# Narrow matmuls at three places, and sums, transposes and a table load moved, in a fused two-block transformer kernel

## What was changed

It adds `settle`: six matmuls with 32-column weights and the 256 columns of `uh`, into a bank that nothing then reads, behind the first product of three steps (the third of the gs/so steps, the seventh of up and the sixth of gt/u2). It moves `x_sum_ahead` from behind the last dn step to two tiles before that step's end, the gate stage's `x_sum` from tile 7 to tile 3, `z_sum` from the second half of a step to the first, the transposes of dt from step 5 to the second half of step 4, a table load from the last dn step but one to the last, and one weight split in up to the step's start. The second query sum goes to bank M0 as the others do.

```diff
-    SUM_AT = (3, 7)
+    NARROW, N_SETTLE = 32, 6
+    SETTLE_AT = {start_of["gs"] + 2: "M4", U0 + 6: "M1", G0 + 5: "M1"}
...
-        def Q_BANK(jq):
-            return ("M4", M4) if jq == 2 else ("M0", M0)
...
-                if n == D_LAST - 1 or (s.kind, s.j) in (("wo", 2), ("o2", 2)) and s.last:
+                if (s.kind, s.j) in (("wo", 2), ("dn", 3), ("o2", 2)) and s.last:
                     log_exp_table()
...
+            def settle(n):
+                name = SETTLE_AT[n]
+                take(name)
+                for _ in range(N_SETTLE):
+                    pe.matmul(BANK[name][0:NARROW, 0:T], w_hi[:, n % NHL, 0, 0:NARROW], uh[:, 0, :], start=True, stop=True)
...
                     for i in range(steps[n].kts):
+                        if n == D_LAST and nb == NB - 1 and i == KB - 2:
+                            x_sum_ahead()
                         product_part(n, nb, i)
+                        if n in SETTLE_AT and nb == 0 and i == 0:
+                            settle(n)
...
-                        if n in LATE and (m, b, i) == (n, 0, SUM_AT[LATE[n] // 2]):
+                        if n in LATE and (m, b, i) == (n, 0, 3):
                             x_sum(LATE_NORM[LATE[n] // 2])
...
-                    if nb == 1 and 2 <= n - Z0 < 10:
+                    if nb == 0 and 2 <= n - Z0 < 10:
                         z_sum(n - Z0 - 2)
...
-                        name, bank = Q_BANK(jq)
-                        take(name)
+                        take("M0")
...
-                    if n == 5 and nb == 0:
+                    if n == 4 and nb == 1:
                         pe.wait_ge(S("dt_t"), 1)
...
                 if s.kind == "dn" and s.j == 3 and s.last:
-                    x_sum_ahead()
                     x_sum(2)
                     keep_busy(7)
...
-                ... and n not in LATE and n not in (D_LAST, U0 + 2):
+                ... and n not in LATE and n != D_LAST:
                     split_lo(n + 2)
...
-                        if nb == 1 and n == 5:
+                        if nb == 0 and n == 5:
                             dve.wait_ge(S("dt_tr"), 1)
...
-                        if n == U0 + 2 and nb == NB - 1:
-                            split_lo(n + 2)
```

More of the change, by code:

```diff
@@ L960, in _ @@
                             act.wait_ge(S("qk_done"), NB * (jq - 1))
-                        inverse_root(qr, Q_BANK(jq)[1][:, :], HD, "qroot")
+                        inverse_root(qr, M0[:, :], HD, "qroot")
                     if X0 <= n and NB * (n - X0) + nb - 1 in range(32):
@@ L1326, in _ @@
                     if nb == 0 and n and steps[n - 1].kind in ("dq", "dk", "fq", "fk"):
+                        take("M0")
+                        pe.wait_ge(S("qsq"), NB * (jq + 1))
                         jq += 1
-                        name, bank = Q_BANK(jq)
-                        take(name)
-                        pe.wait_ge(S("qsq"), NB * jq)
-                        pe.matmul(bank[:, :], blk64[:, :], sq[:, 2:4, :].rearrange("p a b -> p (a b)"), start=True, stop=True)\
+                        pe.matmul(M0[:, :], blk64[:, :], sq[:, 2:4, :].rearrange("p a b -> p (a b)"), start=True, stop=True)\
                           .then_inc(S("qsum_done"), 1)
-                        free[name] = ("qsum_read", jq)
+                        free["M0"] = ("qsum_read", jq)
                     if split_late(n):
@@ L1546, in _ @@
                 s = steps[n]
-                if n + 2 < NS and not split_late(n) and s.kind != "xbc" and not adds_tokens(n) and n not in LATE and n not in (D_LAST, U0 + 2):
+                if n + 2 < NS and not split_late(n) and s.kind != "xbc" and not adds_tokens(n) and n not in LATE and n != D_LAST:
                     split_lo(n + 2)
@@ L1687, in _ @@
                         dve.wait_ge(S("qroot"), jq)
-                        ins = dve.scalar_tensor_tensor(qt, Q_BANK(jq)[1][:, :], HD * EPS, qr, ALU.add, ALU.mult)
+                        ins = dve.scalar_tensor_tensor(qt, M0[:, :], HD * EPS, qr, ALU.add, ALU.mult)
                         ins.then_inc(S("qsum_read"), 1)
```

## What the kernel has to compute

```python
# block 1
u  = rms_norm(x, ln1) * (1 + scale1) + shift1
gl, cb, cc, cx, z, xbc, dt = split(u @ w_in)
p_conv = (cb * causal_conv3(cc * cx)) @ w_conv_out
xs, bs, cs = split(silu(causal_conv4(xbc) + b))
y  = ssd_scan(xs * dt, dt * a, bs, cs) + d_skip * xs      # dt = softplus(dt + bias)
p_ssm  = group_rms(y * silu(z)) @ w_ssm_out
x += gate1 * ((sig(gl_conv) * p_conv + sig(gl_ssm) * p_ssm) @ w_o)
u2 = rms_norm(x, ln2) * (1 + scale2) + shift2
x += gate2 * (square(relu(u2 @ w_up)) @ w_down)
x  = rms_norm(x, final_norm)
# block 2
u  = rms_norm(x) * (1 + sc1) + sh1
fq, fk, fv, fg, dq, dk, dv = split(u @ w_in_2)            # q, k: rms per head
x += g1 * (concat(forget_attention, difference_attention) @ w_out_2)
h  = rms_norm(x) * (1 + sc2) + sh2
x += g2 * ((silu(h @ w_gate_2) * (h @ w_up_2)) @ w_down_2)
```

## Where the time went without the edit

| | |
|---|---|
| median of 3 executions | 929.21 us (923.45, 929.21, 930.02) |
| profiled execution, its own time | 923.45 us |
| its span in the profile | 921.6 us |
| PE busy | 891.5 us (97%), 7372 instructions |
| DVE, ACT, POOL busy | 677.8, 542.3, 294.9 us |
| products of the steps (L1143), in the chain that ended last | 58% |
| longest PE wait | 9.7 us, at the start, for squares of ACT |

### One profiled run, no edit

How to read it: one execution, slowest core, us unless ns; L and a number is a source line. 1 busy time by engine, 2 the same in 40 slices (tenths; PEclk the granted TensorE clock), 3 DMA queues, 4 the chain that set the end, 5 groups by cost and what they waited for, 6 DMA issues and landing times.

```text
span 921.6 us, 17795 instructions
## 1 busy us (share of the span) xinstructions
PE 891.5 (97%) x7372; PEld 858.9 (93%) x7372; DVE 677.8 (74%) x870; ACT 542.3 (59%) x840; POOL 294.9 (32%) x266
## 2 busy tenths in 40 slices
PE   5999999999999999999999999989999999999998
PEld 4898999999999999999999999968888989999998
DVE  5988997888686868768888777678895587755442
ACT  4567666556877864477565344557687674544431
POOL 5700003443467811176754111210003562112100
PEclk9999999999999999999999999998999999999999
DMA  9754546666676679853988887423243449754560
GB/s 365 293 213 169 192 174 240 229 229 229 229 295 232 259 268 319 299 180 137 330 303 298 303 297 278 158 92 138 92 138 108 167 142 343 268 206 175 175 225 24
DMA packets 36112, 203.02 MB, mean 220 GB/s; under 512 B 4928, under 2 KB 6080, under 8 KB 17216
## 3 DMA queue, kind: packets, MB, share of 16 engines
q1 hardware_dynamic: 36032, 201.89, 60.8%
HBM read 200.82 MB, written 1.05 MB: 219 GB/s over the span
## 4 chain that ended last, share of the span: by engine, by line
PE 64%; issue 13%; DVE 12%; ACT 5%; POOL 4%; DMA 1%; SPq 0%; POOLq 0%; ACTq 0%; DVEq 0%
PE acc L1143 58%; DVE w_lo L1393 2%; ACT w_hi L719 2%; DVE ada_w L1451 2%; DVE cv L1596 2%; POOL rt L616 1%; POOL ul L622 1%; DMA ada_w<-in_ada_tiles 1%; PE m L1216 1%; DVE qk L1697 1%; DVE fr L1417 1%; POOL maps L663 1%; PE acc L1108 1%; DVE maps L1691 1%; DVE rt L1692 1%
## 5 line engine op out<-in xcount | busy, mean ns | idle before, releaser
L1393 DVE TENSOR_TENSOR w_lo<-raw,w_hi 128x2048 fp32r<-128x2048 f32 x141 | 324.5, 2302 | 130.2 <-ACT w_hi L719 130.1
L1143 PE MATMUL acc<-uh,w_hi 128*128 128x256 f32 x1320 | 374.8, 284 | 4.7 <-DVE cv L1596 2.0
L1143 PE MATMUL acc<-ul,w_hi 128*128 128x256 f32 x1320 | 367.8, 279 | 0.0
L1143 PE MATMUL acc<-uh,w_lo 128*128 128x256 f32 x1320 | 367.6, 278 | 0.0
L719 ACT ACTIVATE w_hi<-raw 128x2048 fp32r<-128x2048 f32 x141 | 266.2, 1888 | 76.2 <-PE acc L1143 76.1
L1143 PEld LDWEIGHTS acc<-uh,w_hi 128*128 128x128 f32 x1320 | 250.1, 189 | 11.9 <-issue 6.6
L1143 PEld LDWEIGHTS acc<-ul,w_hi 128*128 128x128 f32 x1320 | 250.2, 190 | 0.4 <-issue 0.2
L1143 PEld LDWEIGHTS acc<-uh,w_lo 128*128 128x128 f32 x1320 | 249.7, 189 | 0.0
L1143 PE MATMUL acc<-hidh,w_hi 128*128 128x256 f32 x432 | 119.2, 276 | 0.0
L1143 PE MATMUL acc<-hidl,w_hi 128*128 128x256 f32 x432 | 119.2, 276 | 0.0
L1143 PE MATMUL acc<-hidh,w_lo 128*128 128x256 f32 x432 | 119.2, 276 | 0.0
(11 more groups left out here) (366 smaller groups left out, 1579.0 us busy)
## 6 DMA issues: line engine op xcount, KB each, us to landing
raw<-in_tiles SPq DMA_DIRECT2D x137, 1024.0 KB, 5.5
colw<-in_ada_cols SPq DMA_DIRECT2D x80, 512.0 KB, 5.4
ada_w<-in_ada_tiles SPq DMA_DIRECT2D x8, 1024.0 KB, 16.9
raw<-in_rest SPq DMA_DIRECT2D x4, 768.0 KB, 5.2
cact<-in_c_rows SPq DMA_DIRECT2D x2, 512.0 KB, 4.4
xT<-in_x SPq DMA_DIRECT2D x1, 1024.0 KB, 7.4
first_w<-in_tiles SPq DMA_DIRECT2D x1, 1024.0 KB, 16.9
out<-xT SPq DMA_DIRECT2D x8, 128.0 KB, 3.1
```

The source lines that it names most:

```text
L1143: ins = pe.matmul(o, l, r, start=(s.k == 0 and i == 0 and not j), stop=(s.last and i == s.kts - 1 and j == 2))
L1393: dve.tensor_tensor(lo, raw_of(n), hi.bitcast(F32), ALU.subtract).then_inc(S("lo_ready"), 1)
```

## Forecast, written ahead of the run

TensorE, busy for 97% of the span, was taken to set the time. From the fast execution, 923.5 + 2.0 + 1.7 - 0.6 - 0.5 = 926.1 us; the prediction was 926.5 us, range 919 to 933.

## Timing with the edit

The kernel now needs 0.57% more time.

The changed kernel takes 929.88 us in median (20 executions, 927.16 to 933.79), the kernel before 923.86 us beside it (20 executions, 920.21 to 936.15). The ratio is 1.0057, with a 95% interval of 1.0038 to 1.0078: slower by 0.6%. The profiled execution of after took 927.08 us.

The account below looks back on a forecast made before the run.

Parts of the forecast that it names:

- The z sums: z stage, sums moved to the first half of a step: should be hidden, with no time added.
- The early sum in the last down step: End of the down projection, sum moved ahead of the last two tiles: last residual and squares about 1.7 us later.
- The table load: Table load moved to the last down step: should be hidden, with no time added.
- The narrow matmuls: Six at each of three places: 18 x 0.113 = 2.0 us added, the places already at the closer spacing.
- a guess that they end the wider spacing: Narrow matmuls, as a fresh start, end long wider-spacing stretches more reliably; 1,500 matmuls at 4.4 ns make 6.6 us.
- The dt transposes: Transposes of dt moved forward: frees at most the 0.6 us TensorE wait on dta.
- The gate stage's sum: Gate stage, earlier sum of squares: frees perhaps 0.5 us of the 1.9 us wait on ul.
- The bank of the second query sum: Second query sum, bank changed: should be hidden, with no time added.
- The sum of 926.1 us: Whole kernel, from the fast execution: 923.5 + 2.0 + 1.7 - 0.6 - 0.5 = 926.1 us, against before's median 929.2.

## Review

### Why the prediction was wrong

**The main cause.** The change asks for three things before their inputs are there, and what stands behind them in TensorE's or VectorE's program starts only after them. The z sums, moved half a step forward, make TensorE stand for POOL's pair sums: 2.53 us, and the same 2.53 us with this move alone on the kernel before. The early sum in the last down step costs 1.99 us, and 1.9 us with this move alone. The weight split at the start of the third up step keeps VectorE from emptying accumulators: 1.49 us. The split was not moved alone; the two traces that have it moved show a loss there (1.49 and 3.1 us), the five other changed ones none. Together 6.0 us. With these three put back and the rest of the change kept, the kernel takes 922.12 us, 0.35% less than before (0.9965, 0.9932 to 0.9999), while the changed kernel is 0.57% slower: 0.9% lies between the two, some 8.5 us, with about 0.4% of uncertainty, in which 6.0 us has room. What more there is, if anything, stays open.

**The z sums, said to be hidden: the step that failed most.** The prediction put them at nothing and gave no reason; they had no wait in before. The slack had to be measured: the first pair sum that TensorE then waited for had ended 1.9 us ahead of its matmul, and the move was 2.8 us. The three waits come to 2.8 us and cost 2.5.

**The split in up, not priced at all.** The prediction has no term for this move, which is on VectorE. It cost 1.49 us, though it adds no work: VectorE waits 1.63 us for the weights that ScalarE rounds and then splits them for 2.29 us, with two finished products queued behind, and TensorE waits 2.3 us for their accumulators.

**The early sum in the last down step, 1.7 us.** Right in mechanism and near in size: 1.99 us in the traces of before and after. The table load, said to be hidden, was: the loss is 1.9 us with the table load left where it was.

**The narrow matmuls, 2.0 us, and a guess that they end the wider spacing.** The cost is right, 0.68 us for each group, and the guess held wherever it could be seen. Alone on the kernel before they made it 0.54% faster (0.9946, 0.9915 to 0.9977), and in that trace the products go from 117 to 113 ns apart across a group, as they do across one group of the changed kernel. Taken out of the changed kernel alone, they left it at 1.0085 times before (1.0043 to 1.0126), not clear of the 1.0057 with them, but with times from 927.12 to 941.08 us instead of 927.16 to 933.79. With the three moves put back, twelve times with the narrow matmuls lie between 921.29 and 923.35, ten without them between 919.01 and 935.35. Whether it is their narrowness that does it was not tried.

**The dt transposes, at most 0.6 us.** Mis-sized. Every kernel that has this move runs 1.4 to 1.5 us ahead of before at the ninth step and keeps it. The prediction counted one wait of TensorE, on dta. Behind that one, in the eighth step, a wait of 0.7 us on the convolution's VectorE work went too, and that step became 1.76 us shorter; 0.3 us were lost ahead of it, where TensorE now waits 1.2 us for the transposes' own input.

**The gate stage's sum, a gain of 0.5 us.** It came to 0.2: the first gate step lost 1.5 us, waiting 2.5 us for the running sum of squares, and the next steps got 1.7 back: the wait of 1.1 us there on the normalised data (ul) is gone.

**The bank of the second query sum, said to be hidden.** Right as far as the traces show, though that of after seems to have a gain of 3.2 us in the attention stage. From the first dq to the first fv product before took 92.27 us with three stretches of 3.4 us at half the granted clock, after 89.07 us with two. Three other kernels had no such stretch there, and with them the bank makes no difference: 88.34 us with the old one (the narrow matmuls alone added to before), 88.37 and 88.34 with the new one (the changed kernel with the three moves put back, and without its narrow matmuls). With two stretches the old bank took 90.62 us and the new one 89.07 and 89.40; where the stretches lie differs there, and what that is worth stays open.

**The sum's foot.** The sum of 926.1 us was built on one execution of 923.45 us, and the forecast of 926.5 us then set against 929.21 us, a median of three; so 2.6 us of added time was called a gain. Twenty executions of before gave 923.86 us. Against them the forecast is 2.6 us slower, the way that was measured, where 6.0 us came out. The sum itself lacked the two steps that were missed, 2.53 + 1.49 = 4.0 us; it had 0.3 us too little each for the last down step and the gate's sum, and it left out 0.9 us of the gain at dt: 926.1 + 4.0 + 0.6 - 0.9 = 929.8 us, where 929.88 was measured. That they agree so closely is chance: the execution of after whose trace gave these terms took 927.08 us, with an attention stage 3.2 us shorter than before's.

### What to carry to other kernels

No wait in the profile does not mean room: before a consumer is moved forward, measure how long ahead of it its producer ends, and compare that with the length of the move. In these traces what waited at the head of TensorE's or VectorE's program held up finished work behind it; a split or a sum goes behind what others want soon. And where times of one program scatter, lay the starts of the same matmuls of two traces side by side: a shift that grows by the same small amount at every step is a rate, one that jumps is a wait.

### What the runs showed of the hardware

The same stream of 256-column matmuls runs in one of two spacings at full granted clock (2.4 GHz): 113.3 ns (5.44 us for a step of 48) or 0.213 us a step more, 117.8 ns. Either holds for dozens of steps on end, over the whole last stage in one trace, and with the narrow matmuls the scatter shrinks: 921.98 to 926.37 us with them alone, where before's times beside them lie between 921.13 and 936.38. Six matmuls with 32-column weights ended the wider spacing at each of the three groups, in three kernels, that met it. It also ended without them: in the trace of before where two products started 180 ns apart (326.8 us), and again behind starts 245 and 221 ns apart (440.5 us); it had begun behind a wait of 0.32 us (434.9 us). So in these traces it begins and ends at interruptions of the row of products; what makes one of them start it and another end it, and whether a group of full matmuls would do as well, was not tried. The weight loads of the narrow ones differ, as the trace of the kernel with the narrow matmuls alone shows:

```profile
335.25 0.19 PEld L1145 LDWEIGHTS acc<-ysh,w_lo 128*128 128x128 f32 x1
335.37 0.68 PEld L1159 LDWEIGHTS m<-uh,w_hi 128*32 128x32 f32 x6
```

A narrow load has 108 ns (median of the line's 18), a full one 188, longer than the spacing.

The Trainium skill, "TensorE: Matmul & The Clock Gate", section "Back-to-back issue gap", puts the gap of a 256-column matmul by itself at 262 cycles, an estimate of 109.2 ns at 2.4 GHz, and says that in a stream of weight loads and matmuls both set the spacing. Both spacings measured here, 113.3 and 117.8 ns, are wider than that estimate; the measured ones decide.

In some executions the granted clock fell to half in the attention stage, and in others not, with TensorE about as busy. The windows of before, and then of the kernel with the narrow matmuls alone (us, busy of each engine, PEclk, DMA share, GB/s):

```profile
612.00:624.00 12.00, 8.47 (x59) 7.07 (x60) 10.28 (x16) 6.65 (x9) 0.00 (x0) 0.92 0.36 122
...
636.00:648.00 12.00, 10.22 (x58) 8.79 (x58) 10.88 (x29) 7.62 (x14) 0.55 (x1) 0.78 0.24 87
```

```profile
612.00:624.00 12.00, 7.91 (x61) 5.97 (x60) 9.58 (x12) 8.47 (x13) 0.00 (x0) 1.00 0.45 168
...
636.00:648.00 12.00, 10.22 (x74) 8.43 (x72) 10.89 (x29) 7.62 (x15) 0.56 (x1) 1.00 0.26 89
```

PE was busy for 8.5 of 12 us where the clock first fell in before, and for 7.9 of 12 us in the same window of the other, where it stayed at 2.4 GHz. Three stretches of 3.4 us at 1.2 GHz cost before 92.27 - 88.34 = 3.9 us in the attention stage, next to the kernel with the narrow matmuls alone. That kernel had one such stretch in the gate stage instead, from 751.8 us, where before had none, and lost 1.6 us there; so not all of the 3.9 us is won by an execution that goes through attention at 2.4 GHz.
